# First loads of a two-block transformer kernel in another order, with the squares of x summed as its pairs land

**Trace summary.** One profiled execution on the slowest core, in us unless ns is written; L12 is line 12 of the kernel. 1 busy time (PEld: TensorE's weight loads), 2 busy tenths in 40 slices (PEclk: granted clock), 3 DMA queues, 4 the chain that ended last, 5 costly groups with the idle time before them and its releaser, 6 DMA issues.

```text
span 2817.5 us, 47060 instructions
## 1 busy us (share of the span) xinstructions
PE 2708.9 (96%) x18110; PEld 2490.9 (88%) x18110; DVE 1805.9 (64%) x2092; ACT 1324.0 (47%) x1602; POOL 255.7 (9%) x181
## 2 busy tenths in 40 slices
PE   7999969999999999999999999899899999999997
PEld 7989969998999888888888889899778888889996
DVE  6555785654544677777675457997576777675444
ACT  4344553434533455555553344634445555554332
POOL 4000001230001100000001222500310000000010
PEclk9999989999999999999999999999999999999998
DMA  6554413555544555555555555445345555555553
GB/s 222 189 179 160 154 60 135 195 179 193 183 140 137 178 185 184 186 185 184 186 187 189 189 190 176 135 170 175 128 164 187 186 186 182 187 187 182 185 181 105
DMA packets 187999, 485.27 MB, mean 172 GB/s; under 512 B 14765, under 2 KB 14773, under 8 KB 187472
## 3 DMA queue, kind: packets, MB, share of 16 engines
q1 hardware_dynamic: 186064, 474.01, 49.9%
q0 software_dynamic: 1792, 9.18, 0.9%
HBM read 481.02 MB, written 2.11 MB: 171 GB/s over the span
## 4 chain that ended last, share of the span: by engine, by line
PE 90%; DVE 7%; ACT 2%; issue 1%; DMA 0%; ACTq 0%; POOL 0%; SPq 0%; DVEq 0%
PE ps L1654 89%; DVE w_lo L1015 1%; DVE acc L1468 1%; ACT w_hi L625 1%; DVE op L1061 1%; DVE hbuf L1624 1%; DMA raw<-in_weights 0%; DVE x_res L1627 0%; DVE proj L1033 0%; DVE r_c L1195 0%; DVE pa L1514 0%; ACT hbuf L988 0%; ACT yres L980 0%; DVE r_j L1271 0%; DVE mq L1033 0%
## 5 line engine op out<-in xcount | busy, mean ns | idle before, releaser
L1654 PE MATMUL ps<-op,w_hi 128*128 128x256 f32 (+1 forms) x7232 | 1815.2, 331 | 57.5 <-DVE op L1061 37.7
L1015 DVE TENSOR_TENSOR w_lo<-raw,w_hi 128x1024 fp32r<-128x1024 f32 x900 | 1134.8, 1263 | 921.2 <-ACT w_hi L625 920.1
L625 ACT ACTIVATE w_hi<-raw 128x1024 fp32r<-128x1024 f32 x900 | 950.5, 1059 | 1200.7 <-PE ps L1654 1193.6
L1654 PE MATMUL ps<-op,w_lo 128*128 128x256 f32 x5024 | 1422.9, 283 | 0.0
L1654 PEld LDWEIGHTS ps<-op,w_hi 128*128 128x128 f32 x7232 | 1230.6, 192 | 197.7 <-DVE w_lo L1015 39.2
L1654 PEld LDWEIGHTS ps<-op,w_lo 128*128 128x128 f32 x5024 | 963.6, 192 | 0.1
L1654 PE MATMUL ps<-g,w_hi 128*128 128x256 f32 (+1 forms) x2112 | 499.9, 319 | 0.0
L1654 PE MATMUL ps<-g,w_lo 128*128 128x256 f32 x1408 | 395.4, 281 | 0.0
L1654 PEld LDWEIGHTS ps<-g,w_hi 128*128 128x128 f32 x2112 | 349.3, 188 | 31.7
L1654 PEld LDWEIGHTS ps<-g,w_lo 128*128 128x128 f32 x1408 | 264.1, 188 | 0.0
L1654 PE MATMUL ps<-w_hi,op 128*128 128x512 f32 x512 | 160.0, 391 | 0.0
(11 more groups left out here) (250 smaller groups left out, 1564.4 us busy)
## 6 DMA issues: line engine op xcount, KB each, us to landing
raw<-in_weights SPq DMA_DIRECT2D x900, 512.0 KB, 4.2
x_res<-in_x SPq DMA_DIRECT2D x1, 2048.0 KB, 8.4
x_res<-in_x POOLq DMA_DIRECT2D x1, 2048.0 KB, 7.8
mem_x<-in_mem POOLq DMA_DIRECT2D x1, 2048.0 KB, 8.7
out_x<-x_res POOLq DMA_DIRECT2D x8, 256.0 KB, 2.3
rel_rev<-rel_dram POOLq DMA_DIRECT2D x1, 1024.0 KB, 7.3
hg_con<-in_hg_consts POOLq DMA_DIRECT2D x1, 576.0 KB, 4.8
par<-in_params POOLq DMA_DIRECT2D x1, 546.0 KB, 9.2
```

Source lines behind the costliest of these rows:

```text
L625: nc.scalar.activation(w_hi[:, s], raw[:, s], ACT.Copy).then_inc(hi_rounded, 1)
L1015: TT(w_lo[:, s], raw[:, s], w_hi[:, s].bitcast(F32), ALU.subtract).then_inc(chunk_split, 1)
L1654: return nc.tensor.matmul(out, lhsT, rhs, start=start, stop=stop, skip_group_check=True)
```

**Timings so far.**

- Median of 3 runs: 2820.14 us (2819.0 to 2823.2)
- Profiled execution, its own time: 2819.26 us
- Its span: 2817.5 us
- Mean granted TensorE clock: 0.984
- TensorE busy: 2708.9 us (96%)
- VectorE, ScalarE, GpSimd busy: 64%, 47%, 9%
- Chain that ended last: PE 90%, DVE 7%, ACT 2%, issue 1%
- First matmul: 18.30 us
- TensorE idle between 18.3 and 110 us: 0.6 us
- GpSimd's sum of the squares of x: 34.66 to 57.93 us
- Matmuls that flip the table, begin and length: 52.54 us, 3.62 us
- Loads in the first 16 us: 287, 309 and 364 GB/s in 0 to 8, 8 to 12, 12 to 16 us

**Computes.**

```python
def rmsnorm(x, w):
    xf = x.astype(jnp.float32)
    y = xf * lax.rsqrt(jnp.mean(xf * xf, axis=-1, keepdims=True) + EPS)
    return (y * w.astype(jnp.float32)).astype(x.dtype)
...
    h = rmsnorm(x, norm_mix_w[layer])
    proj = h @ w_in[layer]                       # 2048 x 7168
...
    bias = bias_table[t5_bucket(rel)].transpose(2, 0, 1)   # 32 buckets x 8 heads
```

**Change tried.** The weights' chunk 0 is loaded first, then 16 columns of the parameters (the norm's weight), then x in 8 loads of a pair each, with chunks 1, 2 and 3 behind pairs 1, 2 and 3. The table's inputs are issued once pair 1 has landed, the other parameters and the constants once pair 5 has. ScalarE runs a one-element activation first and splits in the order chunk 0, pair 0, chunk 1, pair 1, chunks 2 and 3, as VectorE does. GpSimd no longer waits for the table before it sums: it sums pair j as it has landed, stores the table ahead of pair 4 and loads it back ahead of pair 6. The small product for the table moves from ahead of chunk 2 to ahead of chunk 5, the sum over partitions from ahead of chunk 13 to ahead of chunk 12, and the flip from ahead of chunk 11 to ahead of chunk 14; its reading by ScalarE moves from slot 13 to slot 17.

```diff
@@ -312,7 +312,9 @@
 
 
         raw_loaded = [sem(f"raw_loaded{i}") for i in range(SLOTS)]
-        params_loaded, consts_loaded, x_loaded = sem("params_loaded"), sem("consts_loaded"), sem("x_loaded")
+        params_loaded, consts_loaded, norm_loaded = sem("params_loaded"), sem("consts_loaded"), sem("norm_loaded")
+        small_cleared = sem("small_cleared")
+        x_loaded = [sem(f"x_loaded{j}") for j in range(KT // 2)]
         mem_loaded, pool_w_loaded = sem("mem_loaded"), sem("pool_w_loaded")
         table_loaded, rel_stored, rel_loaded = sem("table_loaded"), sem("rel_stored"), sem("rel_loaded")
         hi_rounded, chunk_split, chunk_used = sem("hi_rounded"), sem("chunk_split"), sem("chunk_used")
@@ -485,9 +487,13 @@
         @block.sync
         def _(sp):
 
-            sp.dma_start(x[:, :, :], A["x"]).then_inc(x_loaded, 16)
-            for s in range(SLOTS):
-                sp.dma_start(raw[:, s], A["weights"][s]).then_inc(raw_loaded[s], 16)
+            norm0 = slice(PCOL["norm_mix_w"], PCOL["norm_mix_w"] + KT)
+            sp.dma_start(raw[:, 0], A["weights"][0]).then_inc(raw_loaded[0], 16)
+            sp.dma_start(par[:, norm0], A["params"][:, norm0]).then_inc(norm_loaded, 16)
+            for j in range(KT // 2):
+                sp.dma_start(x[:, 2 * j:2 * j + 2], A["x"][:, 2 * j:2 * j + 2]).then_inc(x_loaded[j], 16)
+                if 0 < j < SLOTS:
+                    sp.dma_start(raw[:, j], A["weights"][j]).then_inc(raw_loaded[j], 16)
 
             def whole_chunks(first, end):
                 with sp.Fori(first // SLOTS, end // SLOTS) as i:
@@ -521,18 +527,16 @@
         @block.gpsimd
         def _(pool):
 
-            pool.dma_start(par[:, :], A["params"]).then_inc(params_loaded, 16)
-            pool.dma_start(con[:, :], A["consts"]).then_inc(consts_loaded, 16)
-            pool.dma_start(lam_in[:, :, :], A["lam"].partition_broadcast(P)).then_inc(consts_loaded, 16)
+            pool.wait_ge(x_loaded[1], 16)
             pool.dma_start(relb[0:33, :], A["rel_bias"]).then_inc(table_loaded, 16)
             pool.dma_start(onehot[:, :], A["onehot"]).then_inc(table_loaded, 16)
             pool.dma_start(flip[:, :], A["flip"]).then_inc(table_loaded, 16)
-
-            pool.wait_ge(rel_copied, 1)
-            pool.dma_start(rel_dram, rel_row[:, :]).then_inc(rel_stored, 16)
-            pool.wait_ge(rel_stored, 16)
-            shifted = bass.AP(rel_dram.tensor, 0, [[1, P], [NREL, HEADS], [1, TOK]])
-            pool.dma_start(rel_rev[:, :, :], shifted).then_inc(rel_loaded, 16)
+            pool.wait_ge(x_loaded[5], 16)
+            rest = slice(PCOL["norm_mix_w"] + KT, NPAR)
+            pool.dma_start(par[:, rest], A["params"][:, rest]).then_inc(params_loaded, 16)
+            pool.dma_start(con[:, :], A["consts"]).then_inc(consts_loaded, 16)
+            pool.dma_start(lam_in[:, :, :], A["lam"].partition_broadcast(P)).then_inc(consts_loaded, 16)
+
             steps = Steps(pool, pool_steps)
             TT = nc.gpsimd.tensor_tensor
 
@@ -570,7 +574,18 @@
                 return lambda j: pool.wait_ge(x_updated, 8 * v + j + 1)
 
             once = lambda s: (lambda j: pool.wait_ge(s, 16) if j == 0 else None)
-            sums(x, once(x_loaded))
+            def x_and_table(j):
+
+                pool.wait_ge(x_loaded[j], 16)
+                if j == 4:
+                    pool.wait_ge(rel_copied, 1)
+                    pool.dma_start(rel_dram, rel_row[:, :]).then_inc(rel_stored, 16)
+                if j == 6:
+                    pool.wait_ge(rel_stored, 16)
+                    shifted = bass.AP(rel_dram.tensor, 0, [[1, P], [NREL, HEADS], [1, TOK]])
+                    pool.dma_start(rel_rev[:, :, :], shifted).then_inc(rel_loaded, 16)
+
+            sums(x, x_and_table)
 
             pool.wait_ge(std_ready, STD_END[0])
             pool.dma_start(hg_con[:, :], A["hg_consts"]).then_inc(hg_con_loaded, 16)
@@ -662,23 +677,26 @@
 
             of_weight = lambda name: (lambda t: pc(name, t))
             of_x = lambda v: (lambda j: act.wait_ge(x_updated, 8 * v + j + 1))
-            in_pair = lambda j: round_pair(j, x, of_weight("norm_mix_w"), lambda j: act.wait_ge(x_loaded, 16) if j == 0 else None)
+            in_pair = lambda j: round_pair(j, x, of_weight("norm_mix_w"), lambda j: act.wait_ge(x_loaded[j], 16))
             mem_pair = lambda j: round_pair(j, mem_x, of_weight("mem_kv_norm_w"), lambda j: act.wait_ge(mem_loaded, 16) if j == 0 else None)
             mq_pair = lambda j: round_pair(j, x, of_weight("norm_mem_w"), of_x(0))
             up_pair = lambda j: round_pair(j, x, of_weight("norm_ffn_w"), of_x(1))
             in_2_pair = lambda j: round_pair(j, x, lambda t: w_pair[:, 1, t:t + 1], of_x(2))
             up_2_pair = lambda j: round_pair(j, x, of_weight("norm_ffn_pre_2"), of_x(4))
 
-            act.wait_ge(params_loaded, 16)
+            act.wait_ge(small_cleared, 1)
+            nc.scalar.activation(small[:, 63:64], small[:, 63:64], ACT.Copy)
             split(0, 0)
+            act.wait_ge(norm_loaded, 16)
+            in_pair(0)
             split(0, 1)
-            in_pair(0)
+            in_pair(1)
             split(0, 2)
-            in_pair(1)
             split(0, 3)
 
             def exponents():
 
+                act.wait_ge(params_loaded, 16)
                 act.wait_ge(lam_summed, 2)
                 for i in range(2):
                     nc.scalar.activation(small[:, 2 + i:3 + i], small[:, i:i + 1], ACT.Exp).then_inc(lam_exped, 1)
@@ -696,7 +714,7 @@
                 root(0, True)
 
             run_product(act, GM["da_fm"], split, nothing, both(by_slot(in_pair, SLOTS, range(2, 8)), at_slot(11, exponents),
-                                                               at_slot(13, bias_out), at_slot(15, in_root)))
+                                                               at_slot(15, in_root), at_slot(17, bias_out)))
 
 
             def probs(item):
@@ -1071,12 +1089,13 @@
             up_2_pair = low_pair("up_2", x, of_weight("norm_ffn_pre_2"))
 
 
-            dve.wait_ge(params_loaded, 16)
+            nc.vector.memset(small[:, 63:64], 0.0).then_inc(small_cleared, 1)
+            dve.wait_ge(norm_loaded, 16)
             split(0, 0)
+            in_pair(0)
             split(0, 1)
-            in_pair(0)
+            in_pair(1)
             split(0, 2)
-            in_pair(1)
             split(0, 3)
 
             def table_out():
@@ -1088,6 +1107,7 @@
             def scalars():
 
                 dve.wait_ge(consts_loaded, 32)
+                dve.wait_ge(params_loaded, 16)
                 for i in range(2):
                     nc.vector.tensor_tensor_reduce(out=hbuf[:, i, 0, 0:64], in0=lam_in[:, 2 * i], in1=lam_in[:, 2 * i + 1], scale=1.0, scalar=0.0,
                                                    op0=ALU.mult, op1=ALU.add, accum_out=small[:, i:i + 1]).then_inc(lam_summed, 1)
@@ -1119,7 +1139,7 @@
                 steps.wait()
 
             run_product(dve, GM["da_fm"], split, take(GM["da_fm"], lambda b, i: proj[:, 24 + 8 * b + 2 * i:26 + 8 * b + 2 * i], 0),
-                        both(by_slot(in_pair, SLOTS, range(2, 8)), at_slot(5, table_out), at_slot(10, scalars), at_slot(12, scalars_on),
+                        both(by_slot(in_pair, SLOTS, range(2, 8)), at_slot(8, table_out), at_slot(10, scalars), at_slot(12, scalars_on),
                              at_slot(16, lambda: inverse_root(0, True))), slots={SLOTS + i: (i,) for i in range(4)})
 
 
@@ -1775,21 +1795,21 @@
 
             def beside_first(b, c):
 
-                if (b, c) == (0, 2):
+                if (b, c) == (0, 5):
                     pe.wait_ge(table_loaded, 48)
                     mm(ps[0:HEADS, 4, 0:NREL], relb[0:33, :], onehot[:, :], True, True).then_inc(rel_sum, 1)
-                if (b, c) == (0, 11):
+                if (b, c) == (0, 12):
+                    pe.wait_ge(consts_loaded, 32)
+                    sums(0, True)
+                if (b, c) == (0, 14):
                     pe.wait_ge(rel_loaded, 16)
+                    pe.wait_ge(std_ready, STD_END[0])
                     for h in range(HEADS):
                         last = mm(ps[:, 4 + h // 2, (h % 2) * TOK:(h % 2 + 1) * TOK], flip[:, :], rel_rev[:, h], True, True)
                         if h % 2:
                             last.then_inc(bias_flipped, 1)
-                if (b, c) == (0, 13):
-                    pe.wait_ge(consts_loaded, 32)
+                if (b, c) == (1, 0):
                     pe.wait_ge(bias_made, 4)
-                    sums(0, True)
-                if (b, c) == (1, 0):
-                    pe.wait_ge(std_ready, STD_END[0])
 
             product(GM["da_fm"], op_hi, op_lo, halves("in"), beside_first)
             product(GM["da_v"], op_hi, op_lo, halves("in"))
```

**After the run.** The kernel needs nearly the same time, 0.28% less.

| | before | after |
|---|---|---|
| Median | 2821.01 us (9 runs) | 2813.68 us (9 runs, 2812.04 to 2815.16) |
| Ratio to before | | 0.9972, 95% interval 0.9963 to 0.9981 |
| Span of the profiled execution | 2817.5 us | 2810.9 us |
| First matmul | 18.30 us | 8.56 us |
| First eviction of the first product's block 0 | 77.51 us | 70.94 us |

The kernel became 7.3 us faster (0.28%). TensorE started 9.74 us earlier, but at the end of the first block of 16 chunks only 6.6 us of that were left, and the spans differ by the same 6.6 us. That match is close by luck in part: from the first eviction to the end of the span, the same work took between 2739.6 and 2741.7 us in the eight profiled executions of this document.

What follows compares the result with a forecast made beforehand. TensorE was taken to bound the kernel from its first matmul. 2820.1 less 9.8 for the earlier start plus 0.5 for GpSimd slowing VectorE gave 2810.8 us; predicted 2811 us, range 2807 to 2815.5 us.

Steps and rivals of the forecast that it cites:

- TensorE bounds the stretch: From the first matmul at 18.30 us to 110 us: TensorE idle only 0.6 us, so its start and later starvation count.
- The start: Kernel start: chunk 0 at about 5 us, pair 0 at 6 to 6.5, first matmul at about 8.5, 9.8 us earlier.
- VectorE is by then over two chunks ahead: First block, when GpSimd pauses after four pairs (about 12 us): VectorE's lead keeps the loss to 0.5 us.
- GpSimd ends at 41 to 44 us: First block: GpSimd's sums of x end then, before the sum over partitions ahead of chunk 12 at about 45.5 us.
- The small products cost the same in their new places: Between the first block's chunks: the moved small products cost the same as before; no time added.
- The rival to the forecast: First block: slowed VectorE starves TensorE, delays table, sum and flip; 3 us at three places, 2819.5 us; within 0.2%: 0.13.

**Why the prediction was right, with one term too small.**

The kernel became faster because TensorE's first matmul came 9.74 us earlier (8.56 instead of 18.30 us), as the first chunk of weights lands ahead of x; waits of 3.06 us inside the first block, from VectorE slowed beside GpSimd, took a part of it back. The prediction said 2811 us (2807 to 2815.5) and faster; it came out at 2813.68 us. The gain was forecast as 9.3 us and measured as 7.3 us by the medians and 6.6 us by the traces. Its steps:

- **TensorE bounds the stretch, so an earlier start goes through to the end.** Right: before, its matmuls have no gap between the first one and 110 us. The first matmul moved 9.74 us, the waits inside the first block took 3.06 us back, and the span fell by 6.6 us. It holds to about 2 us only: so much does the rest of the kernel differ between executions.
- **The start: chunk 0 at about 5 us, pair 0 at 6 to 6.5 us, first matmul at 8.5 us, 9.8 us earlier.** Right: ScalarE began chunk 0 at 4.17, pair 0 at 6.60 us, and the first matmul stood at 8.56 us. That it was met to 0.1 us is luck in part: in four other kernels with the same first loads the first matmul stood at 8.93 to 10.57 us. The earlier start is the main cause of the outcome: the weights' chunk 0 lands ahead of the 2 MB of x and no longer behind them. With the rest of the change kept and x loaded first again, the first matmul stood at 17.00 us and the kernel took 2819.76 us, no different from before. Of these 8.4 us about 6.6 are the late chunk; 1.8 are GpSimd's early sums, which then slow VectorE's first pair.
- **"VectorE is by then over two chunks ahead", so that 0.5 us is enough for what may come back.** This is the term that was mis-sized: 3.1 us came back. The prediction saw that VectorE is slowed beside GpSimd's sums (2.45 us for a pair instead of 0.88) and that GpSimd pauses after four pairs, but it gave no working for VectorE's lead and left out when the chunks land. When GpSimd paused, at 27.1 us, TensorE was at chunk 5 (begun at 26.46 us) and VectorE had just finished the pair that chunk 6 needs, at 27.4 us: it was not one chunk ahead. Chunk 4 was queued behind all of x, was there only at 17.31 us, and VectorE stood idle for it from 15.1 to 18.4 us, while GpSimd began at 16.66 us. From 18.4 us to chunk 11 VectorE had no idle time: TensorE waited 0.9 us ahead of chunk 4 and 1.8 us ahead of chunk 11, and 0.34 us for the sum.
- **GpSimd ends at 41 to 44 us, ahead of the sum at 45.5 us.** Wrong: it started at 16.66 instead of 14 us, could store the table only at 34.19 us, and ended at 48.63 us; the sum had to wait 0.34 us for it.
- **The small products cost the same in their new places.** Wrong for one of them. The flip takes 3.62 us in both, but ahead of chunk 11 it had given VectorE time. With the new loads and the late sums, moving the flip alone to ahead of chunk 14 made a wait ahead of chunk 11 (1.26 us idle, 1.5 us lost); with the flip in its old place there was none.
- **The rival to the forecast, that slowed VectorE starves TensorE early and passes the table on late, so that the sum and the flip wait too, 3 us at each of three places.** Its mechanism occurred, at two of its three places and with a third of its price: TensorE was starved for 2.7 us (ahead of chunks 4 and 11), the sum waited 0.34 us, the flip did not wait. Its time was also added up wrongly by a little: 2820.1 - 9.8 + 9 is 2819.3, not 2819.5 us.

That the loss is VectorE slowed beside GpSimd, and that the late chunk or the moved operations cost nothing without it, is shown by the run that left out seven of the eight squares: with the late chunk and all places as changed, TensorE did not wait, and the kernel took 2810.97 us. Loading chunk 4 earlier, with GpSimd summing, gave 2813.35 us, as good as nothing: the wait ahead of chunk 4 was gone and the one ahead of chunk 11 longer. With the changed loads alone, and GpSimd and the table as before, it took 2811.57 us with no wait of TensorE in the trace: summing x early and moving the table's work brought no time and took about 3 us in the traces. In the medians that is 2.1 us, which their intervals do not separate. The two parts do not add up: early sums with the table's work in its old places lost 3.4 us in waits (2814.88 us), late sums with the flip alone moved 1.5 us (2813.57 us).

**What to carry to other kernels.**

At the start of a kernel, order the loads by when the bounding engine needs them, the smallest complete set first; here that was 0.5 MB of weights and a pair of x in front of the other 1.75 MB of x, and with it undone and the rest of the change kept, no gain was left. Work that is moved forward off the critical path is not free when it slows an engine that feeds the bound one: place it where that engine has its lead, and count the lead from when its inputs land. A long operation of the bound engine may hide a slow stretch of its feeder; before moving it, look at what the feeder does beside it.

**What the runs showed of the hardware.**

- VectorE's operations with two SBUF inputs do not slow in proportion beside GpSimd's; the time added is of the order of one instruction of GpSimd (1.0 to 2.4 us), whatever their own length. One of 0.17 us (128x8) took 1.97 us, one of 0.88 us (two instructions) 2.69 to 2.87 us, one of 1.23 us (128x1024) at most 2.34 us. Short ones lose most in proportion. GpSimd pays too: its 128x512 operations took 1.06 us when VectorE stood idle and up to 2.42 us beside it.
- TensorE starts at little more than half its later pace, and for how long differs from execution to execution of nearly the same program: counted in threes, the matmuls stood 0.64 us apart three times in one run, four times in before and in after, eight times in two others, and then 0.36 us. Each such distance costs 0.28 us, so the start alone is worth over 1 us either way. The granted clock of the windows read 1.00 (the level of 2.4 GHz) there all the same, though the pace of 0.64 us is the one that stood beside a granted clock of 0.50 in the next point. Two windows of the run with the loads alone (window, its length, then PE, PEld, VectorE, ScalarE and GpSimd busy, granted clock, DMA share, GB/s; 14 and 16 matmuls recorded in 3 us):

```profile
9.00:12.00 3.00, 3.00 (x14) 3.00 (x15) 0.96 (x1) 1.96 (x4) 1.71 (x3) 1.00 1.04 416
12.00:15.00 3.00, 3.00 (x16) 3.00 (x15) 2.21 (x4) 2.01 (x2) 0.00 (x0) 1.00 1.06 367
```

  The Trainium skill, page "TensorE: Matmul & The Clock Gate", section "What's actually happening", says that the number of slow matmuls at the start varies from run to run of the same kernel; the trace agrees, with 3 to 8 groups of three.
- In the run with chunk 4 loaded earlier, a wait of 2.49 us of TensorE in mid-work was followed by a granted clock of 0.50 (the level of 1.2 GHz) for some 3 us and cost 1.6 us more; waits of 1.55 us (in after) and 1.26 us (late sums, flip moved) were followed by full pace. Each is one execution. A wait can so cost more than its length.
- The landing of the first pair of x, with the same loads ahead of it, was between 6.60 and 8.60 us in the profiled executions (by the start of its rounding), and the first matmul between 8.56 and 10.57 us. Why was not looked into; it may be a part of the scatter of a kernel's runs, 3 to 6 us from the fastest to the slowest.
